# Sums of squares of keys and queries: one four-pass product, or two one-pass products of high and low parts

## The chip, the cores and the metric

The kernel runs on one core of one Trainium2 chip. The metric is the device time of one launch in microseconds (us). The engines are TensorE (PE, with PEld for its weight loads), VectorE (DVE), ScalarE (ACT), GpSimd (POOL) and SyncE (SP), which issues the DMAs of the stage that matters here.

## The reference, cut to what matters

The program is one layer of a bidirectional encoder on two requests of 256 tokens (512 tokens in all, width 1024). One combined projection feeds two mixers, then come a merge, an expert layer and a gated addition. The change touches one place, the normalisation of the queries and keys of the gated-delta mixer:

```python
def l2norm(t):
    return t * lax.rsqrt(jnp.sum(t * t, axis=-1, keepdims=True) + EPS)

qkv = jax.nn.silu(centred_depthwise_conv(qkv, conv_w).astype(f32))
q, k, v = jnp.split(qkv, 3, axis=-1)
q, k, v = l2norm(heads(q)), l2norm(heads(k)), heads(v)   # 8 heads of 128 channels
```

So there are 16 sums of squares (8 heads of keys and 8 of queries), each over the 128 channels of a head, for every one of the 512 tokens.

## The kernel before, in words

The change lies in `project_stage`, the first stage. It computes 40 tiles of channels, each of 128 channels (partitions) by 512 tokens. Tile t is the product of a 1024 x 128 slice of the weights with the normalised tokens; eight steps over the 1024 inputs are accumulated in PSUM bank t % 4. The numbers are float32, but TensorE is to run in its one-pass mode (fp32r), so every operand is split into a high part (rounded to fp32r) and a low part (the rest), and each step is three products: high by high, high by low, low by high (`products`, L174 to L183). A tile is thus 24 matmuls of 512 columns.

Weights come in chunks of two tiles (256 columns), in two slots. For chunk c ScalarE writes the high part (`split(c)`, L543, one instruction of 128 x 2048), and GpSimd the low part (`w - high`, L458, 128 x 2048, released by the semaphore `high`, signals `low`). SyncE loads chunk c + 2 into the slot once `low` of chunk c is there.

The order of each engine is written out by hand, in one loop over t:

- TensorE: `tile_product(t)`; then, for the head whose tile is t - 2 (`LAG = 2`), the sum of squares at L515; then, in some iterations, the products that spread the norms over the partitions (L490) and four transposes of a finished tile (L534). It waits in this order, so a wait at L515 holds everything behind it.
- ScalarE: `copies(t - 1)` (L568), then the centre tap of the convolution from the bank (L585, releases VectorE), then, in iterations of odd t only, `split(t // 2 + 2)`, and then `silu(t - 1)`, which holds SiLU (L555) and, if the tile is a head, its square (L561).
- VectorE: the three other taps (L681), which free the bank, and what belongs to the norms (L652, L664, L667).
- GpSimd: for c from 1 to 19, wait for `high` of chunk c, then the low part of that chunk (L458). Since chunk c is split in iteration t = 2c - 3 of ScalarE, GpSimd begins on it after the product of tile 2c - 3.

The tiles of the keys are t = 8 to 15, those of the queries t = 24 to 31. Their sums of squares are therefore made in iterations 10 to 17 and 26 to 33 of TensorE. The square of a head is a plain float32 tile `s2` (two slots, `SQUARED = 2`). The sum over the 128 channels is a matmul with a selector: `strip` holds ones in one column and zeros elsewhere, and a window of 128 columns of it puts head j in row j of bank 4. Both operands are plain float32, and TensorE takes such a product in several passes. When all 8 are there, ScalarE takes the root.

Of the kernel before, what the change touches and what calls it, by code (L numbers as in the profile page):

```python
# [7 lines left out]
ACT = mybir.ActivationFunctionType  # L8
AX = mybir.AxisListType
F32 = mybir.dt.float32  # L10
F32R = mybir.dt.float32r
U32 = mybir.dt.uint32

P = 128
SEQS = 2
L = 256
T = SEQS * L
# [99 lines left out]
def bits32(x):  # L117

    return x.bitcast(F32)
# [8 lines left out]
AT_XT, AT_OG, AT_CH, AT_WORK, AT_END = 57.25, 73.25, 89.25, 169.25, 222.5  # L128
# [57 lines left out]
def sq(m, name):  # L186
    return m.sq[:, SQUARES.index(name), :]
# [138 lines left out]
def project_stage(nc, m):  # L326
# [10 lines left out]
    NH = GDN_H  # L337
    SQUARED = 2
# [5 lines left out]
    small_r, w_r, split_r = m.region(AT_XT, AT_OG), m.region(AT_OG, AT_CH), m.region(AT_WORK, AT_END - 4.25)  # L344
# [3 lines left out]
    wsh, wsl = small_r.take("w_small_high", [P, KT, 64], F32R), small_r.take("w_small_low", [P, KT, 64], F32R)  # L348
    tab = small_r.take("a_coefficients", [P, 48])
    small_t = small_r.take("small_t", [64, T])  # L350
    s2 = split_r.take("squares_of", [P, SQUARED, T])
    wh, wl = split_r.take("w_high", [P, 2, KT, CC], F32R), split_r.take("w_low", [P, 2, KT, CC], F32R)
    norms = split_r.take("norms_of", [P, T])
    norms_h, norms_l = (split_r.take(f"norms_{x}", [P, T], F32R) for x in ("high", "low"))
    strip = split_r.take("column_strip", [P, NH - 1 + P])
    rows = split_r.take("row_selectors", [P, NH, P], F32R)
    w_in = [m.sem(f"w_slot{j}_loaded") for j in range(2)]
    part_in = [m.sem(f"w_first{h}_loaded") for h in range(2)]
# [8 lines left out]
    squared, summed, rooted, inverted, spread, scaled = (  # L367
        m.sem(x) for x in ("qk_squared", "qk_summed", "qk_rooted", "qk_inverted", "qk_spread", "qk_scaled"))
    split_h, split_l = m.sem("norms_high_done"), m.sem("norms_low_done")
    made, zeroed = m.sem("selectors_made"), m.sem("strip_zeroed")  # L370
    turned, copied = m.sem("turned"), [m.sem(f"turned_copied_{x}") for x in ("act", "dve")]
    par = m.colp[:, COL_CONV:COL_MIX].rearrange("p (c k) -> p c k", k=5)
# [12 lines left out]
    def turns_behind(t):  # L385

        for n, first in enumerate((CH_X + 6, CH_V + 6, CH_V + 14)):
            if first <= t < first + 8:
                return [8 * n + t - first]
        return []  # L390
# [6 lines left out]
    def head_of(t):  # L397

        for n, c in enumerate(FIRST):
            if c <= t < c + NH:  # L400
                return n * NH + t - c
        return None
# [7 lines left out]
    def spread_bank(n):  # L410
        return 5 if n < NH else 4 + n % 2

    with nc.Block() as block:
# [30 lines left out]
        @block.gpsimd  # L444
        def _(pool):
            pool.memset(m.eps[:, :], EPS)
            pool.memset(strip[:, :], 0.0).then_inc(zeroed, 1)
            pool.wait_ge(zeroed, 1)
            pool.memset(strip[:, NH - 1:NH], 1.0).then_inc(made, 1)
            for h in range(2):  # L450
                ks = slice(h * HALF, (h + 1) * HALF)
                pool.wait_ge(part_high, h + 1)
                pool.tensor_tensor(wl[:, 0, ks, :], w[:, 0, ks, :], bits32(wh[:, 0, ks, :]), ALU.subtract).then_inc(part_low, 1)
            pool.wait_ge(small_high, 1)
            pool.tensor_tensor(wsl[:, :, :], ws[:, :, :], bits32(wsh[:, :, :]), ALU.subtract).then_inc(small_low, 1)
            for c in range(1, CHUNKS):
                pool.wait_ge(high, c)
                pool.tensor_tensor(wl[:, c % 2, :, :], w[:, c % 2, :, :], bits32(wh[:, c % 2, :, :]), ALU.subtract).then_inc(low, 1)  # L458
                if c == 4:
                    pool.wait_ge(eye_in, 16)  # L460
                    pool.tensor_copy(rows[:, :, :], sq(m, "eye")[:, 0:NH].unsqueeze(2).broadcast_to([P, NH, P])).then_inc(made, 1)

        @block.tensor
        def _(pe):
            def tile_product(t, ready=lambda k: None):
                j = (t // 2) % 2
                f = slice((t % 2) * P, (t % 2 + 1) * P)
                if t >= 2 and t % 2 == 0:
                    pe.wait_ge(low, t // 2)
                if t >= BANKS:  # L470
                    pe.wait_ge(conv, t - BANKS + 1)
                products(pe, m.ps[:, t % BANKS, :], [(wh[:, j, k, f], wl[:, j, k, f]) for k in range(KT)],
                         [(m.nh[:, k, :], m.nl[:, k, :]) for k in range(KT)], ready).then_inc(prod, 1)

            def first(k):
                pe.wait_ge(norm.out_done, k + 1)
                if k % HALF == 0:
                    pe.wait_ge(part_low, k // HALF + 1)

            def spreads(t):  # L480
                for n in spreads_behind(t):
                    if n == 0:
                        pe.wait_ge(made, 2)
                        pe.wait_ge(act_small, 1)
                    if n % NH == 0:
                        pe.wait_ge(split_l, n // NH + 1)
                    if n >= 1:
                        pe.wait_ge(scaled, n if n <= NH else n - 1)
                    for last, part in enumerate((norms_h, norms_l)):
                        ins = pe.matmul(m.ps[:, spread_bank(n), :], rows[:, n % NH, :], part[:, :], start=last == 0, stop=last == 1)  # L490
                    ins.then_inc(spread, 1)

            pe.wait_ge(eye_in, 16)
            norm.pe(pe)
            for t in range(N_CONV):
                tile_product(t, first if t == 0 else lambda k: None)
                if t == 1:
                    pe.wait_ge(small_low, 1)
                    products(pe, m.ps[0:64, 6, :], [(wsh[:, k, :], wsl[:, k, :]) for k in range(KT)],
                             [(m.nh[:, k, :], m.nl[:, k, :]) for k in range(KT)]).then_inc(small_prod, 1)  # L500
                if t == 2:
                    pe.wait_ge(small_staged, 1)
                    for tt in range(TT):
                        last = pe.transpose(m.ps[:, 7, tt * 64:(tt + 1) * 64], small_t[:, tt * P:(tt + 1) * P], sq(m, "eye")[0:64, 0:64])
                    last.then_inc(small_turned, 1)
                k = head_of(t - LAG)
                if k is not None:

                    if k == 0:
                        pe.wait_ge(made, 1)  # L510
                    if k == NH:
                        pe.wait_ge(rooted, 1)
                    pe.wait_ge(squared, k + 1)
                    j = k % NH
                    pe.matmul(m.ps[:, 4, :], strip[:, NH - 1 - j:NH - 1 - j + P], s2[:, k % SQUARED, :], start=j == 0,  # L515
                              stop=j == NH - 1).then_inc(summed, 1)
                if t == DECAYS_AT:
                    pe.wait_ge(const_in, 32)
                    pe.wait_ge(dve_small, 1)
                    g = m.decay[:, :, 32:48]  # L520
                    for n, mask in enumerate(("le", "ge", "gt", "lt")):
                        last = pe.matmul(m.ps[:, 5, n * 64:(n + 1) * 64], sq(m, mask), g, start=True, stop=True)
                    last.then_inc(gate_out, 1)
                spreads(t)
                for g in turns_behind(t):
                    base, _, half, tt = turn(g)
                    if base == CH_K:
                        pe.wait_ge(scaled, 4 * half + 4)
                    else:
                        pe.wait_ge(active, base + 4 * half + 4)  # L530
                    if g >= 2:
                        pe.wait_ge(copied[g % 2], g // 2)
                    for a in range(4):
                        last = pe.transpose(m.ps[:, 6 + g % 2, a * P:(a + 1) * P],  # L534
                                            m.ch[:, base + half * 4 + a, tt * P:(tt + 1) * P], sq(m, "eye"))
                    last.then_inc(turned, 1)
            spreads(N_CONV)

        @block.scalar
        def _(act):  # L540
# [11 lines left out]
            def silu(t):  # L552
                ct = m.ch[:, t, :]
                act.wait_ge(conv, t + 1)
                act.activation(ct, ct, ACT.Silu).then_inc(active, 1)  # L555
                k = head_of(t)
                if k is not None:
                    act.wait_ge(active, t + 1)
                    if k >= SQUARED:
                        act.wait_ge(summed, k - SQUARED + 1)  # L560
                    act.activation(s2[:, k % SQUARED, :], ct, ACT.Square).then_inc(squared, 1)  # L561

            def copies(t):
                for g in turns_behind(t):
# [1956 lines left out]
```

## Time and profile before

| | us |
|---|---|
| median of 3 runs | 2315.92 (2315.01 to 2317.77) |
| the profiled execution's own time | 2317.16 |
| its span in the trace | 2315.4 |

| engine | busy us | share of the span |
|---|---|---|
| PE | 2249.6 | 97% |
| PEld | 1876.4 | 81% |
| DVE | 1487.1 | 64% |
| POOL | 1113.4 | 48% |
| ACT | 910.1 | 39% |

The mean granted clock of TensorE was 0.991 of full speed. The span covers all but 1.8 us of the execution's own time. Matmuls are pipelined: a row gives the time from the start of one to its end, and the next one starts well before that end. So the pace of TensorE is read from the distance between starts, and not from durations. `project_stage` fills about the first 277 us of the span.

### The profile page before, as it was taken

To read this page: it belongs to the slowest core of one execution; us is meant where nothing else is said; L and a number is where in the kernel's file an instruction comes from. 1 tells how busy PE (TensorE), PEld (TensorE's weight loads), DVE (VectorE), ACT (ScalarE), POOL (GpSimd) and SP (SyncE) were. 2 spreads that over 40 slices of the span, in tenths; PEclk is the share of its full clock that TensorE was granted. 3 is DMA by queue.
4 is the path that set the end of the run, shared out by engine and by line. 5 is a ranking of instruction groups with operands and counts; after the bars stand their busy time and mean duration, and the time that the engine had idled before them with its cause. 6 is when DMAs were issued, how large, how long until landed. Compare 5 with 4: busy or idle time off the path is not lost.

```text
span 2315.4 us, 31018 instructions
## 1 busy us (share of the span) xinstructions
PE 2249.6 (97%) x10876; PEld 1876.4 (81%) x10876; DVE 1487.1 (64%) x3499; ACT 910.1 (39%) x1449; POOL 1113.4 (48%) x886
## 2 busy tenths in 40 slices
PE   8999899999979999999999999999999999999998
PEld 6787688888868888888888888888888888888886
DVE  4544566567645344048888888884238887878783
ACT  6454465344424333233333333333323333333343
POOL 3433232445424334325666666666627767565510
PEclk9999999999989999999999999999999999999999
DMA  4222011244334333224444444446569999999940
GB/s 169 87 77 85 16 55 46 94 136 136 122 118 164 99 120 128 73 74 148 140 149 142 145 150 142 144 150 214 173 228 338 380 374 376 344 364 344 364 175 37
DMA packets 160321, 394.71 MB, mean 170 GB/s; under 512 B 27376, under 2 KB 93168, under 8 KB 149872
## 3 DMA queue, kind: packets, MB, share of 16 engines
q1 hardware_dynamic: 125424, 326.32, 40.6%
q0 software_dynamic: 34816, 67.41, 7.9%
q8 instruction: 38, 0.62, 0.1%
q14 instruction: 43, 0.35, 0.0%
HBM read 328.45 MB, written 65.21 MB: 170 GB/s over the span
## 4 chain that ended last, share of the span: by engine, by line
PE 69%; DVE 1%; ACT 1%; issue 0%; DMA 0%; DVEq 0%
PE ps L1324 13%; PE ps L180 11%; PE ps L182 11%; PE ps L181 11%; PE ps L2387 8%; PE ps L2386 8%; PE ps L2385 8%; PE ps L1658 1%; PE ps L2437 1%; PE ps L1407 0%; PE ps L2415 0%; ACT ffn_norm_scaled_sb L1549 0%; DMA merge_slots_sb<-w_gates 0%; DVE h_sb L1367 0%; PE ps L1591 0%
## 5 line engine op out<-in xcount | busy, mean ns | idle before, releaser
L1906 POOL DMA_INDIRECT g_dense<-up_gates_summed_sb,up_gate_at_sb x384 | 421.6, 1098 | 264.8 <-issue 220.8
L180 PE MATMUL ps<-n_high_sb,up_u_high_sb 128*128 128x512 f32 x1024 | 398.4, 389 | 0.0
L182 PE MATMUL ps<-n_high_sb,up_u_low_sb 128*128 128x512 f32 x1024 | 398.4, 389 | 0.0
L181 PE MATMUL ps<-n_low_sb,up_u_high_sb 128*128 128x512 f32 x1024 | 398.3, 389 | 0.0
L2385 PE MATMUL ps<-down_v_high_sb,down_w_high_sb 128*128 128x512 f32 x768 | 298.8, 389 | 0.0
L2387 PE MATMUL ps<-down_v_high_sb,down_w_low_sb 128*128 128x512 f32 x768 | 298.8, 389 | 0.0
L2386 PE MATMUL ps<-down_v_low_sb,down_w_high_sb 128*128 128x512 f32 x768 | 298.8, 389 | 0.0
L1749 DVE TENSOR_TENSOR up_u_low_sb<-up_u_sb,up_u_high_sb 128x1024 fp32r<-128x1024 f32 x128 | 156.5, 1224 | 139.8 <-ACT up_u_high_sb L1925 115.4
L2305 ACT ACTIVATE down_v_high_sb<-down_v_sb 128x1024 fp32r<-128x1024 f32 x120 | 125.8, 1048 | 305.7 <-PE ps L2387 284.5
L2127 POOL DMA_INDIRECT expert_rows_sb<-expert_v,chosen_expert_sb x128 | 164.5, 1285 | 148.8 <-issue 56.2
L1937 ACT ACTIVATE up_gelu_sb<-ps 128x512 f32<-128x512 f32 x128 | 76.6, 598 | 404.4 <-PE ps L182 305.9
L182 PEld LDWEIGHTS ps<-n_high_sb,up_u_low_sb 128*128 128x128 f32 x1024 | 192.2, 188 | 40.0
L181 PEld LDWEIGHTS ps<-n_low_sb,up_u_high_sb 128*128 128x128 f32 x1024 | 192.2, 188 | 39.9
L180 PEld LDWEIGHTS ps<-n_high_sb,up_u_high_sb 128*128 128x128 f32 x1024 | 192.2, 188 | 39.9
L2159 DVE TENSOR_TENSOR down_v_low_sb<-down_v_sb,down_v_high_sb 128x1024 fp32r<-128x1024 f32 x124 | 151.2, 1219 | 79.3 <-ACT down_v_high_sb L2305 59.8
L2117 POOL DMA_INDIRECT down_picked_gelu_sb<-a_dense,chosen_gelu_at_sb x128 | 145.4, 1136 | 71.3 <-issue 71.3
L2386 PEld LDWEIGHTS ps<-down_v_low_sb,down_w_high_sb 128*128 128x128 f32 x768 | 144.1, 188 | 30.0
L2385 PEld LDWEIGHTS ps<-down_v_high_sb,down_w_high_sb 128*128 128x128 f32 x768 | 144.1, 188 | 29.9
L2387 PEld LDWEIGHTS ps<-down_v_high_sb,down_w_low_sb 128*128 128x128 f32 x768 | 144.1, 188 | 29.9
L681 DVE SCALAR_TENSOR_TENSOR channels_sb<-ps,column_params_sb,channels_sb 128x510 f32<-128x510 f32 (+1 forms) x120 | 89.3, 747 | 117.5 <-ACT channels_sb L585 114.6
L1292 POOL TENSOR_TENSOR merge_low_sb<-merge_slots_sb,merge_high_sb 128x2048 fp32r<-128x2048 f32 x19 | 88.5, 4658 | 155.3 <-ACT merge_high_sb L1280 155.3
L458 POOL TENSOR_TENSOR w_low_sb<-w_slots_sb,w_high_sb 128x2048 fp32r<-128x2048 f32 x19 | 87.5, 4608 | 142.8 <-ACT w_high_sb L543 142.8
(353 smaller groups left out, 4619.8 us busy)
## 6 DMA issues: line engine op xcount, KB each, us to landing
up_u_sb<-expert_u SPq DMA_DIRECT2D x128, 512.0 KB
down_v_sb<-expert_v SPq DMA_DIRECT2D x32, 2048.0 KB
a_dense<-up_gelu_sb SPq DMA_DIRECT2D x128, 256.0 KB
g_dense<-nought_sb SPq DMA_DIRECT2D x8, 3072.0 KB, 10.8
down_gelu_sb<-a_dense SPq DMA_DIRECT2D x32, 768.0 KB
down_gates_sb<-g_dense SPq DMA_DIRECT2D x32, 768.0 KB
w_slots_sb<-w_conv SPq DMA_DIRECT2D x19, 1024.0 KB, 4.8
query_slots_sb<-peer_query SPq DMA_DIRECT2D x8, 1024.0 KB, 6.0
```

The lines of the kernel that those rows point to most:

```text
L180: pe.matmul(out, ah, bh, start=k == 0, stop=False)
L181: pe.matmul(out, ah, bl, start=False, stop=False)
L182: last = pe.matmul(out, al, bh, start=False, stop=k == n - 1)
L1324: last = pe.matmul(m.ps[:, banks + f, :], a[u], b[v], start=kt == 0 and n == 0, stop=kt == KT - 1 and n == 2)
L1749: dve.tensor_tensor(ul[:, n, :, :], u[:, n, :, :], bits32(uh[:, n, :, :]), ALU.subtract).then_inc(low, 1)
L1906: pool.indirect_dma_start(cells, at, summed[:, tt, k:k + 1], None).then_inc(stored[tt], 16)
L2117: pool.indirect_dma_start(picked[:, u, k:k + 1], None, gelus, at).then_inc(gelu_in[n % 2], 16)
L2127: pool.indirect_dma_start(m.rows[:, s, :], None, experts, at).then_inc(row_in[s], 16)
L2159: dve.tensor_tensor(vl[b][:, j, :], v[:, b, j, :], bits32(vh[b][:, j, :]), ALU.subtract).then_inc(v_low, 1)
L2385: pe.matmul(m.ps[:, q, :], wh[b][:, j, t], vh[b][:, j, c], start=start, stop=False)
L2386: pe.matmul(m.ps[:, q, :], wh[b][:, j, t], vl[b][:, j, c], start=False, stop=False)
L2387: return pe.matmul(m.ps[:, q, :], wl[b][:, j, t], vh[b][:, j, c], start=False, stop=stop)
```

## The change

The product of the float32 square is replaced by two fp32r products. ScalarE, right after the square, writes its high part `s2_high` with a copy (in `silu`, two more lines). GpSimd writes the low part over the square itself (`s2_low` lies at the same address as `s2`), in a new function `squares_low`, which it calls in its loop over chunks behind the low part of the weights: after chunk c come the heads of tiles 2c - 4 and 2c - 3. TensorE no longer waits for `squared` but for the new semaphore `squared_l`. The selector `strip` becomes fp32r.

```diff
+    s2_low = m.region(AT_WORK, AT_WORK + 4).take("squares_low", [P, SQUARED, T], F32R)
     s2 = split_r.take("squares_of", [P, SQUARED, T])
+    s2_high = m.h_region().take("squares_high", [P, SQUARED, T], F32R)
...
-    strip = split_r.take("column_strip", [P, NH - 1 + P])
+    strip = split_r.take("column_strip", [P, NH - 1 + P + 25], F32R)
...
+            def squares_low(k):
+                pool.wait_ge(squared_h, k + 1)
+                j = k % SQUARED
+                pool.tensor_tensor(s2_low[:, j, :], s2[:, j, :], bits32(s2_high[:, j, :]), ALU.subtract).then_inc(squared_l, 1)
+
             for c in range(1, CHUNKS):
                 pool.wait_ge(high, c)
                 pool.tensor_tensor(wl[:, c % 2, :, :], w[:, c % 2, :, :], bits32(wh[:, c % 2, :, :]), ALU.subtract).then_inc(low, 1)
+                for t in (2 * c - 4, 2 * c - 3):
+                    k = head_of(t)
+                    if k is not None:
+                        squares_low(k)
...
-                    pe.wait_ge(squared, k + 1)
+                    pe.wait_ge(squared_l, k + 1)
                     j = k % NH
-                    pe.matmul(m.ps[:, 4, :], strip[:, NH - 1 - j:NH - 1 - j + P], s2[:, k % SQUARED, :], start=j == 0,
-                              stop=j == NH - 1).then_inc(summed, 1)
+                    column = strip[:, NH - 1 - j:NH - 1 - j + P]
+                    pe.matmul(m.ps[:, 4, :], column, s2_high[:, k % SQUARED, :], start=j == 0, stop=False)
+                    pe.matmul(m.ps[:, 4, :], column, s2_low[:, k % SQUARED, :], start=False, stop=j == NH - 1).then_inc(summed, 1)
...
                     act.activation(s2[:, k % SQUARED, :], ct, ACT.Square).then_inc(squared, 1)
+                    act.wait_ge(squared, k + 1)
+                    act.activation(s2_high[:, k % SQUARED, :], s2[:, k % SQUARED, :], ACT.Copy).then_inc(squared_h, 1)
```

## Rows read from the trace of the kernel before

**Rows 1.** The page: busy time, share, instructions; then the chain that ended last.

```profile
PE 2249.6 (97%) x10876; PEld 1876.4 (81%) x10876; DVE 1487.1 (64%) x3499; ACT 910.1 (39%) x1449; POOL 1113.4 (48%) x886
...
PE 69%; DVE 1%; ACT 1%; issue 0%; DMA 0%; DVEq 0%
```

**Rows 2.** Stretch view: from:to us, PE, PEld, DVE, ACT, POOL busy, clock, DMA.

```profile
30.00:260.00 230.00, 230.00 (x1035) 183.90 (x1034) 117.26 (x152) 111.23 (x139) 84.06 (x19) 1.00 0.23 77
```

**Rows 3.** Groups by line and form, first 420 us: busy, mean ns, idle before.

```profile
L515 PE MATMUL ps<-squares_of_sb,column_strip_sb 128*128 128x512 f32 x32 | 16.3, 591 | 0.0
```

**Rows 4.** Timeline (start us, us, engine, line): both kinds of product and their followers.

```profile
84.56 1.02 PE L515 MATMUL ps<-squares_of_sb,column_strip_sb 128*128 128x512 f32 x2
...
85.41 0.60 PE L534 MATMUL ps<-squares_sb,channels_sb 128*128 128x128 f32 x4
...
160.19 0.39 PE L490 MATMUL ps<-norms_high_sb,row_selectors_sb 128*128 128x512 f32 x1
...
160.65 0.60 PE L534 MATMUL ps<-squares_sb,channels_sb 128*128 128x128 f32 x4
```

**Rows 5.** Timeline of POOL in the two stretches with heads, in brackets idle before.

```profile
81.48 4.59 POOL L458 TENSOR_TENSOR w_low_sb<-w_slots_sb,w_high_sb 128x2048 fp32r<-128x2048 f32 x1 [4.26 <-ACT w_high_sb L543]
94.20 4.60 POOL L458 TENSOR_TENSOR w_low_sb<-w_slots_sb,w_high_sb 128x2048 fp32r<-128x2048 f32 x1 [8.13 <-ACT w_high_sb L543]
...
120.85 4.59 POOL L458 TENSOR_TENSOR w_low_sb<-w_slots_sb,w_high_sb 128x2048 fp32r<-128x2048 f32 x1 [8.53 <-ACT w_high_sb L543]
...
182.19 4.60 POOL L458 TENSOR_TENSOR w_low_sb<-w_slots_sb,w_high_sb 128x2048 fp32r<-128x2048 f32 x1 [8.15 <-ACT w_high_sb L543]
195.80 4.61 POOL L458 TENSOR_TENSOR w_low_sb<-w_slots_sb,w_high_sb 128x2048 fp32r<-128x2048 f32 x1 [9.01 <-ACT w_high_sb L543]
```

**Rows 6.** Timeline of PE: sums of squares in iterations 12, 16, 26 and 28.

```profile
98.09 1.02 PE L515 MATMUL ps<-squares_of_sb,column_strip_sb 128*128 128x512 f32 x2
...
124.74 0.59 PE L515 MATMUL ps<-squares_of_sb,column_strip_sb 128*128 128x512 f32 x1
...
185.70 1.02 PE L515 MATMUL ps<-squares_of_sb,column_strip_sb 128*128 128x512 f32 x2
...
200.16 1.02 PE L515 MATMUL ps<-squares_of_sb,column_strip_sb 128*128 128x512 f32 x2
```

**Rows 7.** Timeline of ACT: squares of the heads of tiles 8 and 9.

```profile
81.96 0.63 ACT L561 ACTIVATE squares_of_sb<-channels_sb 128x512 f32<-128x512 f32 x1
...
86.08 0.63 ACT L561 ACTIVATE squares_of_sb<-channels_sb 128x512 f32<-128x512 f32 x1
```

**Rows 8.** Timeline of POOL: a subtraction of 512 columns, then what follows.

```profile
22.00 1.30 POOL L455 TENSOR_TENSOR w_small_low_sb<-w_small_sb,w_small_high_sb 128x512 fp32r<-128x512 f32 x1 [4.67 <-ACT w_small_high_sb L573]
23.26 4.61 POOL L458 TENSOR_TENSOR w_low_sb<-w_slots_sb,w_high_sb 128x2048 fp32r<-128x2048 f32 x1
```

**Rows 9.** Timeline: TensorE starts again after an idle time; POOL beside a busy DVE.

```profile
276.26 0.50 PE L490 MATMUL ps<-norms_high_sb,row_selectors_sb 128*128 128x512 f32 x1 [2.89 <-DVE channels_sb L652]
...
280.56 3.58 PE L850 MATMUL ps<-channels_sb 128*128 128x256 f32 x8 [2.61 <-DVEq L891]
...
286.05 3.02 POOL L837 TENSOR_TENSOR decay_steps_high_sb<-decay_high_sb,squares_sb 128x512 fp32r<-128x512 f32 x2 [1.77 <-PE ps L870]
...
288.23 0.50 PE L755 MATMUL ps<-n_high_sb,ssd_gate_high_sb 128*128 128x512 f32 x1 [2.26 <-DVE ssd_gate_low_sb L740]
```

**Rows 10.** Stretch view again, around those idle times and the next stage's start.

```profile
274.00:278.00 4.00, 1.70 (x4) 0.68 (x4) 3.42 (x7) 0.63 (x1) 0.00 (x0) 0.88 0.00 0
278.00:284.00 6.00, 3.44 (x9) 2.82 (x10) 2.25 (x8) 4.24 (x16) 3.85 (x4) 0.51 0.31 89
284.00:290.00 6.00, 3.74 (x17) 2.78 (x16) 3.60 (x3) 5.97 (x14) 3.31 (x3) 1.00 0.05 12
...
412.00:416.00 4.00, 0.84 (x2) 0.78 (x3) 0.88 (x2) 2.08 (x7) 2.18 (x4) 0.69 0.34 97
416.00:420.00 4.00, 4.00 (x11) 3.10 (x11) 0.00 (x0) 0.87 (x3) 2.45 (x5) 0.50 0.45 132
```

More of the change, by code:

```diff
@@ L369, in project_stage @@
     split_h, split_l = m.sem("norms_high_done"), m.sem("norms_low_done")
+    squared_h, squared_l = m.sem("qk_squares_high"), m.sem("qk_squares_low")
     made, zeroed = m.sem("selectors_made"), m.sem("strip_zeroed")
@@ L446, in _ @@
             pool.memset(m.eps[:, :], EPS)
-            pool.memset(strip[:, :], 0.0).then_inc(zeroed, 1)
+            pool.memset(bits32(strip[:, :]), 0.0).then_inc(zeroed, 1)
             pool.wait_ge(zeroed, 1)
-            pool.memset(strip[:, NH - 1:NH], 1.0).then_inc(made, 1)
+            pool.memset(bits32(strip[:, NH - 1:NH]), 1.0).then_inc(made, 1)
             for h in range(2):
```

## The prediction

> **What bounds the kernel now.** I read the page first: TensorE is busy for 97% of the span, and the chain of waits runs over TensorE almost alone [rows 1]. For the stage of the change, the view by stretch is the one to look at: from 30 to 260 us TensorE is busy for 230.00 of 230 us, at full clock [rows 2]. No engine's wait shows up in it. So every 0.1 us less on TensorE here is 0.1 us less in the whole, and every wait of TensorE is paid in full. ScalarE (111 us) and GpSimd (84 us) have much idle time in the same stretch. But an average says nothing on whether GpSimd is free at the moment when TensorE wants the low part. For that I read the timeline, engine by engine, around the sums of squares.
>
> **What the change removes.** 16 float32 products (32 records of 591 ns, two for each product) [rows 3]. Their price is the distance between starts: a sum of squares starts at 84.56 and the transposes behind it at 85.41, so 0.85 us. Two one-pass products of the same size, those that spread the norms, start at 160.19, and the transposes behind them at 160.65: 0.46 us [rows 4]. The saving is 0.39 us each, 16 x 0.39 = 6.2 us if nothing is late. The weight loads ahead of both kinds lie under the matmuls before them.
>
> **What it adds on ScalarE.** 16 copies of 128 x 512. The square, an instruction of the same shape, takes 0.63 us [rows 7]; I take 0.6 to 0.7 us with the wait for the square. In an odd iteration the copy stands behind the split of the weights and not before it, so no split is delayed, and ScalarE is then done before the next tile's product ends. Cost 0, covered by ScalarE's idle time ahead of each centre tap; without that cover it would be 16 x 0.7 = 11 us.
>
> **What it adds on GpSimd, and where it stands.** 16 subtractions of 128 x 512. The same operation on the same shape took 1.30 us, and the next instruction started 1.26 us after it [rows 8]. The Trainium skill (GPSIMD Engine Reference, "3.1 Elementwise — side-by-side cycle accounting") gives about 2.6 cycles per element at 1.2 GHz for a two-input operation, which would be an estimated 1.1 us here; the sum below would then be about 1.5 us smaller. I go by the row.
>
> The point is the place in the queue. After chunk c GpSimd takes the heads of tiles 2c - 4 and 2c - 3. It begins chunk c after ScalarE's split, which follows the product of tile 2c - 3, and is busy with it for 4.6 us. TensorE wants the head of tile 2c - 4 right behind its next product, that of tile 2c - 2. Take the first one: chunk 6 is in work from 81.48 to 86.07 [rows 5]. The square of tile 8 starts at 81.96 and is over at 82.6, its high part at about 83.3 [rows 7]; GpSimd can't begin on it before 86.0. TensorE stood at this product at 84.56 [rows 4]. So the low part is late for every head of an even tile, 8 of 16.
>
> For heads of odd tiles it is in time. The square of tile 9 ends at 86.7 [rows 7], its high part at 87.4; GpSimd is through with the even head by then or nearly, and ends at about 88.7, while TensorE wants it only after a further tile's product, over 6 us behind the even one. The low part of the weights doesn't become late: chunk 6 is ready at 86.07 and first used by tile 12, after the product of tile 11, and GpSimd's queue has 4 to 9 us idle ahead of each chunk, in which the odd head's subtraction falls. VectorE frees its banks while TensorE waits; nothing else is behind.
>
> **The sum.** TensorE starts again at: end of L458, plus 1.25 us (the subtraction starts 0.05 us before that end, as in rows 8, and takes 1.30), plus 0.15 us for the semaphore and the refilling of the array. That is the end of L458 + 1.40 us, with bounds of 1.2 (a quarter of L458, 1.15 us, from rows 5, and nearly nothing for the restart) and 1.65 (half of the two L837, 1.5 us, from rows 9, and 0.15). Against the old starts [rows 4 to 6]:
>
> - iteration 10: 86.07 + 1.40 = 87.47, was 84.56: 2.91 later
> - iteration 12: 98.80 + 1.40 = 100.20, was 98.09: 2.11; iterations 14, 30 and 32 repeat it within 0.03 us
> - iteration 16: 125.44 + 1.40 = 126.84. The row at 124.74 is the second record of the product, so its start was 124.74 - 0.43 = 124.31: 2.53
> - iteration 26: 186.79 + 1.40 = 188.19, was 185.70: 2.49
> - iteration 28: 200.41 + 1.40 = 201.81, was 200.16: 1.65
>
> Total 2.91 + 4 x 2.1 + 2.53 + 2.49 + 1.65 = 18.0 us. GpSimd's start hangs on the odd tile's product, which ends before the odd head's sum; so the old distance counts whole, and the 0.39 us saved on the six odd heads with an even head behind them are swallowed: TensorE only arrives earlier at its wait. What is kept: 8 even heads and the last head of each group, 10 x 0.39 = 3.9 us. Net of stalls and products: +14.1 us, with the bounds of the restart 8 x (-0.2 to +0.25), so 12.5 to 16.1.
>
> **The clock.** As the profile would show it, from the end of the last product to the restart, TensorE is idle for about 2.75 us at iterations 10 and 16, 2.3 at five others and 1.9 at one (the distance above, plus the 0.39 from the odd head where there is one, less 0.16 by which a matmul's record outlasts the next one's start). What rows show of such idle times: after 2.26 us the granted clock stayed at 1.00, that is 2.4 GHz; after 2.89 us, with little work behind it, it fell to the lower level of 1.2 GHz (0.88 in the mean of 274 to 278 us, then 0.51); and it fell at the start of the next stage, 0.69 and then 0.50 [rows 9, 10]. My idle times lie between. The price of a fall: from 280.56 to 284 us TensorE worked at the low level, 3.4 us, half of it lost, 1.7 us; from 416 to 420 the whole 4 us, 2.0 us, and the stretch begins before 416. I take 2.0 us, with bounds of 1.7 and 2.6. I put one fall each to the two long idle times, as they are within 0.15 us of the one that was followed by a fall, and none to the six others: +4 us. Bounds: 0 falls, 0 us; 8 falls, 8 x 2.0 = 16 us. The Trainium skill (TensorE: Matmul & The Clock Gate, "HAM oscillation — how this bites in real kernels") says that idle time between bursts of matmuls in a loop brings the clock down to half in every pass, anew each time. Taken literally it gives the 8 falls; the row with 2.26 us speaks against that for short idle times.
>
> **Forecast.** +14.1 + 4 = +18.1 us, all in the first stage. Against the profiled execution's own time, 2317.16 + 18.1 = 2335.3; that execution is 1.2 us above the median of the runs, so the forecast for a median is 2334.0 us, 0.8% slower.
>
> **Rivals.**
>
> - A, the clock falls in all or nearly all eight waits: +14.1 + 16 = +30 us, 2346. For it: the row with 2.89 us. Against: the one with 2.26, to which six of eight are nearer, and that each wait is followed by 10 us of dense matmuls.
> - B, GpSimd's subtraction is slowed by VectorE. In rows 9 two L837 take 3.02 us together where two at 1.26 would be 2.5 us, with VectorE at work on operands in SBUF; up to 0.7 us more for one, 8 x 0.7 = +5.6, so +24 us, 2340. Against: L458 takes 4.59 to 4.61 us each time [rows 5], although VectorE's taps run beside it, and these read one operand from PSUM.
> - C, the other side: the low part comes in time, and the saving stands: -6.2 us, 2309.7. The mechanism would be that GpSimd reaches the even head before TensorE does. It decides at the moment of TensorE's arrival: 84.56 less the 1.4 us, so GpSimd would have to leave L458 by 83.2 and not at 86.07. Only an order in which the square's low part passes the weights', or a split 2.9 us earlier, would bring that. Nothing in the rows speaks for it; TensorE's arrival doesn't move relative to ScalarE's split, as both follow the same product.
> - D, the waits are partly made up elsewhere (the low stretches of the clock at the two stage starts in rows 10 shift or vanish, or a bank wait that the trace hides goes): +5 to +11 us, 2324.
>
> **How the numbers follow.** Forecast (with 0 to 4 falls of the clock: +14 to +22): 0.62. A: 0.17. B: 0.07. D: 0.08. C: 0.03; no change, within it: 0.03. The range goes from 2326, 2 us below the lower bound of the restart without a fall (+12.5, 2328.4), to 2346, that of A. A measurement of this kernel tells about 0.2% (4.6 us) from no change. Faster by more than that 0.03, within it 0.04, slower 0.93.
>
> **What would show it.** Right: the waits of TensorE list the first new product 8 times behind GpSimd's new line, 2 to 3 us each, about 19 us idle in all; the new products start 0.23 us apart; the new subtraction is 1.3 us and follows L458 without a gap for even tiles, and ScalarE for odd ones; the granted clock has a dip behind iterations 10 and 16. Wrong: fewer than 8 waits or waits below 1.5 us (the place in the queue misread), 16 waits (odd heads late as well), the clock at 1.00 through the stage (then +14), or below 1.00 behind each wait (then A).

## The result, and the profile after

The changed kernel takes 2336.39 us (median of 6 runs, 2334.55 to 2339.52), against 2316.12 us of the kernel before in the same comparison: a ratio of 1.0087, 95% interval 1.0074 to 1.0100, 20.3 us slower. The forecast was 2334.0 us, with a range of 2326 to 2346.

The profile's page for the changed kernel shows TensorE with as much busy time as before [rows 1] on a span that is 17.3 us longer; ScalarE gained 16 instructions and 9.9 us. TensorE's busy time hides the change: the products that it saves and the slow stretches shown below offset each other in it.

```profile
span 2332.7 us, 31050 instructions
...
PE 2249.1 (96%) x10876; PEld 1878.9 (81%) x10876; DVE 1487.7 (64%) x3499; ACT 920.0 (39%) x1465; POOL 1111.3 (48%) x902
```

The view of waits of TensorE from 30 to 300 us (engine, what waited, for whom: us in all, times, longest) had nothing in it before the wait at 276 us in the kernel before [rows 2, 9]. Now it begins with this:

```profile
PE ps L528 <- POOL squares_low_sb L462: 18.2, 8, 2.7
PE ps L502 <- DVE channels_sb L667: 2.9, 1, 2.9
```

L528 is the first of the two new products, L462 GpSimd's new subtraction, L466 is what was L458. The timeline at iteration 12 shows how it comes about; it answers to the 98.09 in rows 6 and to the 94.20 in rows 5:

```profile
97.30 4.59 POOL L466 TENSOR_TENSOR w_low_sb<-w_slots_sb,w_high_sb 128x2048 fp32r<-128x2048 f32 x1 [8.04 <-ACT w_high_sb L556]
101.86 1.27 POOL L462 TENSOR_TENSOR squares_low_sb<-squares_of_sb,squares_high_sb 128x512 fp32r<-128x512 f32 x1
...
103.18 0.50 PE L528 MATMUL ps<-squares_high_sb,column_strip_sb 128*128 128x512 f32 x1 [2.21 <-POOL squares_low_sb L462]
...
103.52 0.39 PE L529 MATMUL ps<-squares_low_sb,column_strip_sb 128*128 128x512 f32 x1
...
103.71 1.28 POOL L462 TENSOR_TENSOR squares_low_sb<-squares_of_sb,squares_high_sb 128x512 fp32r<-128x512 f32 x1 [0.58 <-ACT squares_high_sb L576]
103.75 0.61 PE L547 MATMUL ps<-squares_sb,channels_sb 128*128 128x128 f32 x4
```

The reader sees the subtraction of the even head start 0.03 us before the end of the weights' low part, with no idle time, since its input had long been there; TensorE, idle for 2.21 us, goes on 0.05 us after the subtraction's end. The second subtraction, that of the odd head, waits for ScalarE (0.58 us), is over at 104.99 and is wanted only at 111.24. The two new products and the transposes start at 103.18, 103.52 and 103.75: 0.57 us, of which 0.11 is the start after the idle time; without one it is 0.46 us.

The eight waits are 2.73, 2.21, 2.20, 2.65 us (keys) and 2.27, 1.76, 2.20, 2.18 us (queries). Behind some of them the clock falls. The view by stretch (from:to, its length, busy times, then the granted clock), of 7.5 us from half a microsecond ahead of the restart, for the second, the fourth and the sixth wait:

```profile
102.68:110.18 7.50, 7.00 (x26) 5.66 (x27) 1.42 (x2) 1.51 (x3) 1.72 (x2) 0.77 0.42 140
135.88:143.38 7.50, 7.00 (x31) 5.79 (x32) 0.98 (x2) 1.26 (x3) 1.75 (x2) 1.00 0.40 140
216.37:223.87 7.50, 7.00 (x33) 5.81 (x34) 2.44 (x4) 1.94 (x4) 1.74 (x2) 1.00 0.43 140
```

A mean clock of 0.77 in 7.5 us is 0.23 x 7.5 = 1.7 us lost, all of it with TensorE at work: part of the stretch ran at 1.2 GHz and the rest at 2.4 GHz. That happened behind the second, third, fifth and seventh wait.

**Where the 20 us went.** The last wait of the stage, on VectorE's scaling, ended at 276.26 before [rows 9] and at 297.23 after, 21.0 us later. 0.5 us of it is older than the change: GpSimd's chunk ahead of the first head starts at 82.02, where it was 81.48 [rows 5]. So the stage is 20.4 us longer. Four falls of the clock are 4 x 1.7 = 6.9 us; 13.5 us are waits less savings.

Behind the stage this one execution won 3.7 us back, in several small steps, and so the two spans differ by 17.3 us only. The two largest steps lie where the clock fell in the kernel before and less or not at all in the changed one. The same view, first of the kernel before:

```profile
433.00:439.00 6.00, 5.38 (x32) 5.27 (x33) 2.53 (x7) 2.50 (x6) 1.00 (x2) 0.72 0.00 0
687.00:697.00 10.00, 9.51 (x30) 7.61 (x31) 5.18 (x7) 6.59 (x7) 3.75 (x1) 0.68 0.64 218
```

and of the changed one, about 19 and 18 us later:

```profile
452.00:458.00 6.00, 5.04 (x42) 4.49 (x40) 4.05 (x11) 2.97 (x6) 1.90 (x4) 1.00 0.09 27
705.00:715.00 10.00, 9.48 (x36) 7.75 (x37) 4.60 (x6) 5.96 (x6) 3.04 (x1) 0.83 0.64 220
```

0.28 of 6 us and 0.15 of 10 us are 1.7 and 1.5 us. The distance between the kernels shows both: GpSimd's instruction at 433.65 comes 19.7 us later in the changed kernel (453.38), its next one at 438.73 only 18.1 us later (456.85), and VectorE's at 705.41 16.6 us later (721.98). It is scatter: from the last wait of the stage to the end of the span it took 2039.1 us before and 2035.5 here, and anything from 2034.9 to 2039.7 in the twelve traces of this document, whose programs are alike from there on. The median of the runs, 20.3 us, doesn't hold this luck.

### The profile page after: what moved, and what is told of

Read it like the earlier page. It is cut to its first block, busy times and chain, and to the rows that moved or that the text cites. A ratio compares the mean times of both kernels' runs of the same rounds, so it can differ in the third digit from the quotient of the medians.

```text
span 2332.7 us, 31050 instructions
## 1 busy us (share of the span) xinstructions
PE 2249.1 (96%) x10876; PEld 1878.9 (81%) x10876; DVE 1487.7 (64%) x3499; ACT 920.0 (39%) x1465; POOL 1111.3 (48%) x902
## 4 chain that ended last, share of the span: by engine, by line
PE 67%; DVE 1%; DMA 1%; ACT 1%; issue 0%; POOL 0%; DVEq 0%; POOLq 0%
PE ps L1339 13%; PE ps L182 11%; PE ps L181 10%; PE ps L180 10%; PE ps L2400 7%; PE ps L2402 7%; PE ps L2401 7%; PE ps L1673 1%; PE ps L2452 1%; DMA down_picked_gelu_sb<-a_dense,chosen_gelu_at_sb 0%; DMA a_dense<-up_gelu_sb 0%; PE ps L1422 0%; PE ps L2430 0%; ACT ffn_norm_scaled_sb L1564 0%; POOL down_picked_gelu_sb L2132 0%
## 5 line engine op out<-in xcount | busy, mean ns | idle before, releaser
L1921 POOL DMA_INDIRECT g_dense<-up_gates_summed_sb,up_gate_at_sb x384 | 409.5, 1066 | 267.4 <-issue 223.5
L2142 POOL DMA_INDIRECT expert_rows_sb<-expert_v,chosen_expert_sb x128 | 153.8, 1201 | 166.4 <-DVE h_sb L2192 62.1
L466 POOL TENSOR_TENSOR w_low_sb<-w_slots_sb,w_high_sb 128x2048 fp32r<-128x2048 f32 x19 | 87.5, 4604 | 138.8 <-ACT w_high_sb L556 138.8
```

The costliest lines, as they stand in the source:

```text
L1921: pool.indirect_dma_start(cells, at, summed[:, tt, k:k + 1], None).then_inc(stored[tt], 16)
L2142: pool.indirect_dma_start(m.rows[:, s, :], None, experts, at).then_inc(row_in[s], 16)
```

## The experiments

The leading theory: the loss is GpSimd's order alone. The low part of an even head is queued behind 4.6 us of work on the weights, TensorE stands for it in program order, and the clock's falls come on top; the new products as such are a gain. The rivals: the added work slows what runs beside it; or it is the clock's doing in the main.

**The even head ahead of the weights (e1).** In GpSimd's loop:

```diff
+                if head_of(2 * c - 4) is not None:
+                    squares_low(head_of(2 * c - 4))
                 pool.wait_ge(high, c)
                 pool.tensor_tensor(wl[:, c % 2, :, :], ...).then_inc(low, 1)
-                for t in (2 * c - 4, 2 * c - 3):
-                    k = head_of(t)
-                    if k is not None:
-                        squares_low(k)
+                if head_of(2 * c - 3) is not None:
+                    squares_low(head_of(2 * c - 3))
```

> The changed kernel with GpSimd's order altered: the low part of the square of an even tile goes ahead of the low part of the weights of chunk c, that of the odd tile stays behind it. All work is kept. Theory 1 (the loss is the place in GpSimd's queue, the products themselves save 0.39 us each): the eight waits of TensorE go, at most 0.3 us is left in iterations 10 and 16, the clock stays at 1.00 in the stage, and the time is 6 us below the kernel before: 2310 us. Theory 2 (the loss is the added work as such, on ScalarE and GpSimd, which slows what runs beside it): still 12 to 20 us above before, 2328 to 2336. Theory 3 (the low part of the weights becomes the late one once it stands behind the square): waits at the first matmul of tiles 2c, 1 to 3 us each, 2315 to 2330.

Measured: 2310.08 us against 2315.62, ratio 0.9975 (0.9966 to 0.9984). Moving two lines is worth 26 us. The timeline at iteration 12:

```profile
95.64 0.63 ACT L576 ACTIVATE squares_high_sb<-squares_of_sb 128x512 fp32r<-128x512 f32 x1
96.35 1.29 POOL L462 TENSOR_TENSOR squares_low_sb<-squares_of_sb,squares_high_sb 128x512 fp32r<-128x512 f32 x1 [5.49 <-ACT squares_high_sb L576]
97.60 4.62 POOL L468 TENSOR_TENSOR w_low_sb<-w_slots_sb,w_high_sb 128x2048 fp32r<-128x2048 f32 x1
...
98.02 0.39 PE L528 MATMUL ps<-squares_high_sb,column_strip_sb 128*128 128x512 f32 x1
98.25 0.39 PE L529 MATMUL ps<-squares_low_sb,column_strip_sb 128*128 128x512 f32 x1
```

The subtraction is now over at 97.64 and TensorE comes at 98.02, with 0.4 us in hand; for the first head, in iteration 10, it just missed (over at 85.05, TensorE was idle for 0.06 us). The two products are 0.23 us apart. From 80 to 260 us TensorE was busy for 179.94 of 180 us at full clock, so the low part of the weights, now ready at 102.22 and not at 98.80, 3.4 us later, was not late either. The rivals "added work as such" and "weights late" are out: every added instruction is still there.

**TensorE asks one tile later (e2).**

```diff
-    LAG = 2
+    LAG = 3
```

> The changed kernel with LAG = 3 in place of 2: TensorE asks for each sum of squares one tile later, GpSimd's order is as in the changed kernel. Theory 1: no wait on GpSimd is left, the products save 6.2 us; the norms of the queries come one tile later, so two more spreading products with their scalings stand behind the last tile, 1.5 to 2.5 us more: 2311 to 2313 us. Theory 2 (the added work as such): 2328 to 2336.

Measured: 2310.62 us, ratio 0.9978 (0.9969 to 0.9987), no wait on GpSimd. The same cure from the other end of the semaphore. The 1.2 us between it and what the saving alone would give (2309.4) lie within the interval, so the longer tail was not resolved.

**The saving without GpSimd (e3).**

```diff
-                for t in (2 * c - 4, 2 * c - 3):
-                    k = head_of(t)
-                    if k is not None:
-                        squares_low(k)
...
-                    pe.wait_ge(squared_l, k + 1)
+                    pe.wait_ge(squared_h, k + 1)
...
-                    pe.matmul(m.ps[:, 4, :], column, s2_low[:, k % SQUARED, :], ...)
+                    pe.matmul(m.ps[:, 4, :], column, s2_high[:, k % SQUARED, :], ...)
```

> GpSimd's 16 subtractions are left out, and the second product takes the high part again in place of the low part; TensorE waits for ScalarE's high part only. ScalarE's copies and the 32 one-pass products stay. Theory 1: the saving alone, 16 x 0.39 = 6.2 us below before, 2310 us, no wait at the sums. Theory 2 with its seat on ScalarE: above before. If the products save nothing: 2316 us.

Measured: 2309.63 us against 2315.62, ratio 0.9971 (0.9959 to 0.9983), 6.0 us less, with ScalarE's copies in place. TensorE was busy for 180.00 of 180 us from 80 to 260 us. The interval of the runs leaves 4 to 9 us for the saving; the traces say it more closely. From the start of GpSimd's chunk 6 to the end of the last wait of the stage it is 276.26 - 81.48 = 194.8 us before and 269.75 - 81.31 = 188.4 us here, 6.3 us less. So the saving is the forecast 6.2 us, and ScalarE's part costs nothing.

**The waits without the saving (e4).**

```diff
-                    pe.matmul(m.ps[:, 4, :], column, s2_high[:, k % SQUARED, :], start=j == 0, stop=False)
-                    pe.matmul(m.ps[:, 4, :], column, s2_low[:, k % SQUARED, :], start=False, stop=j == NH - 1).then_inc(summed, 1)
+                    pe.matmul(m.ps[:, 4, :], bits32(column), bits32(s2_high[:, k % SQUARED, :]), start=j == 0,
+                              stop=j == NH - 1).then_inc(summed, 1)
```

> The changed kernel, but with the one four-pass float32 product in place of the two one-pass ones, over the high part alone (the low part is made and waited for, and not added). It has the waits without the saving. Theory 1: TensorE restarts at the same distance from GpSimd's chunk, so the eight delays of the sum, 18.0 us, stay whole, plus 1.8 us for each fall of the clock; with four falls as in the changed kernel's profile 25 us above before, 2341; 18 to 32 us above is in line. Without the wait as the cause: 2316.

Measured: 2340.23 us against 2315.62, 24.6 us more by the medians; ratio 1.0097 (1.0081 to 1.0112). The waits on GpSimd and the clock behind the second of them:

```profile
PE ps L528 <- POOL squares_low_sb L462: 16.0, 8, 2.7
```

```profile
103.00:110.50 7.50, 7.01 (x24) 5.21 (x25) 1.74 (x3) 1.86 (x3) 1.71 (x2) 0.77 0.39 140
```

The idle time is 2.2 us less than in the changed kernel and the loss 4 us more. Both follow from the sum: six of the eight even heads come behind an odd one whose product is 0.39 us longer again, so TensorE arrives later by that (6 x 0.39 = 2.3) at a restart that has not moved; and the 3.9 us that the changed kernel keeps are gone. In numbers: the eight delays with the restart as measured, 17.4 us, and four falls of the clock in this trace, 6.9 us, are 24.3 us. The four runs lie far apart (2334.70 to 2343.11), so their median can't confirm this to less than some 4 us; the trace can. From chunk 6 to the last wait it is 301.24 - 81.92 = 219.3 us, 24.5 more than before. With e3 this gives the two halves of the change by the same measure, -6.3 and +24.5. Their sum, 18.2, is 2.2 us below the +20.4 of both together; by the theory it must be below, by the 2.3 us of the saving that vanish in the waits.

**ScalarE's square ahead of its split as well (e5, run twice; the second as e10).** On top of e1, in ScalarE's loop:

```diff
+                early = head_of(t - 1) is not None
+                if t and early:
+                    silu(t - 1)
                 if t % 2 == 1 and t // 2 + 2 < CHUNKS:
                     split(t // 2 + 2)
-                if t:
+                if t and not early:
                     silu(t - 1)
```

> As the kernel with the even head ahead of the weights on GpSimd, and on ScalarE too the SiLU, square and high part of a head go ahead of the split of the weights. Theory 1: as that kernel, 6 us below before (2310 us), with no wait left in iterations 10 and 16; the low part of the weights comes about as late as there. If ScalarE's 1.9 us split ahead of the square did not matter, the two are equal within 0.3 us. If the low part of the weights becomes late through this order, waits at the first matmul of tiles 2c and 2312 us or more.

> The kernel with the head ahead of the weights on both ScalarE and GpSimd, once more: 6.0 us below before, and no fall of the clock in the stage.

Measured: 2308.83 against 2314.69 us (ratio 0.9974, 0.9964 to 0.9983), and 2310.57 against 2316.99 us (0.9972, 0.9962 to 0.9983): 5.9 and 6.4 us below before, no wait in the sums, and the clock at 1.00 from 80 to 260 us in both traces. It can't be told from e1 by time; in its trace the subtraction of iteration 12 is over 2.2 us ahead of TensorE (93.70 + 1.30 against 97.17), where it was 0.4 us in e1, so it is the safer of the two. Any of e1, e2 and e5 beats both kernels.

**The subtraction on VectorE (e6).** Behind VectorE's taps of iteration t, for the head of tile t - 1 (the calls in GpSimd's loop are left out here):

```diff
+                k = head_of(t - 1)
+                if k is not None:
+                    dve.wait_ge(squared_h, k + 1)
+                    dve.tensor_tensor(s2_low[:, k % SQUARED, :], s2[:, k % SQUARED, :], bits32(s2_high[:, k % SQUARED, :]), ALU.subtract).then_inc(squared_l, 1)
```

> The changed kernel with the 16 subtractions on VectorE, behind its taps of the same iteration, and not on GpSimd. The square and its high part both lie in SBUF. Theory A (VectorE and GpSimd can't both read two operands there: VectorE's L667 takes 2.74 us beside GpSimd's L458, and 1.22 us is enough for twice its size elsewhere): for even tiles the subtraction ends with L458 or shortly behind it, 3 to 4 us instead of 0.7, TensorE waits about 1.2 us there eight times (+10 us, less 6.2 us saved): 2316 to 2322 us. Theory B (the engines don't hinder each other): 0.7 us each, no wait, 2310 us.

Measured: 2326.99 us against 2314.69, ratio 1.0053 (1.0038 to 1.0069), 12.3 us slower. The timeline of VectorE at iterations 11 and 12:

```profile
97.45 3.34 DVE L700 TENSOR_TENSOR squares_low_sb<-squares_of_sb,squares_high_sb 128x512 fp32r<-128x512 f32 x1 [1.33 <-ACT squares_high_sb L572]
100.71 0.68 DVE L658 COPY ssd_tokens_sb<-ps 128x512 f32<-128x512 f32 x1
101.31 2.30 DVE L692 SCALAR_TENSOR_TENSOR channels_sb<-ps,column_params_sb,channels_sb 128x508 f32<-128x508 f32 x3
103.53 0.68 DVE L700 TENSOR_TENSOR squares_low_sb<-squares_of_sb,squares_high_sb 128x512 fp32r<-128x512 f32 x1
```

The same instruction takes 0.68 us for the odd head and 3.34 us for the even one. In the same trace GpSimd's chunk runs from 95.65 to 100.24, and TensorE goes on at 100.84: the subtraction does its 0.6 us of work when GpSimd is through. This is what the Trainium skill states (SBUF — State Buffer, "SBUF: two separate sides"): a VectorE instruction with two operands in SBUF and a GpSimd instruction take the shared pair of ports for a whole instruction each, and the later one blocks; the trace agrees. The mechanism of theory A held, its price did not: I had taken the 6.2 us saving off eight waits, though 6 x 0.39 of it vanishes in them, and left the clock out. With the restart at 0.60 us behind the chunk instead of 1.40, 18.0 - 6.4 - 3.9 = 7.7 us, plus two falls of 1.7 in its trace, is 11.1 us. From chunk 6 to the last wait it is 288.88 - 81.07 = 207.8 us, 13.0 more than before. 0.9 of the rest are two new waits of TensorE on VectorE's scaling of the keys (0.41 us at 194.69, 0.46 at 211.97); 1 us stays unexplained. The waits on the subtraction here were 12.7 us in all, 1.6 us each and not 1.2.

**The changed kernel again, twice (e7, e9).**

> The changed kernel as it is, for a second trace. Theory 1: again eight waits of TensorE on GpSimd, 18.2 us in all and each within 0.1 us of the first trace. The number of falls of the clock behind them is not fixed by the program: between 2 and 6 where the first trace had four, each worth 1.7 to 1.8 us, and the end of the stage moves by just that.

> The changed kernel as it is, a third trace, on the same chip as the kernel with filled waits. Eight waits, 18.2 us in all; 3 to 5 falls of the clock behind them, at other iterations than in at least one of the two traces before; about 20 us above before.

Measured: 2336.19 against 2314.69 us (+21.5) and 2334.78 against 2316.99 (+17.8), ratios 1.0096 (1.0081 to 1.0112) and 1.0078 (1.0063 to 1.0094). The waits repeat within 0.03 us; their sums are 18.2 and 18.3 us. From chunk 6 to the last wait it is 216.8 us in both, 22.0 more than before and 1.6 more than in the first trace, for one fall more. The falls of the clock do not quite repeat. In the order of the eight waits, each lost 1.7 us (stretches of 7.5 us that average 0.77) or nothing:

| trace | 1st | 2nd | 3rd | 4th | 5th | 6th | 7th | 8th |
|---|---|---|---|---|---|---|---|---|
| idle, us | 2.73 | 2.21 | 2.20 | 2.65 | 2.27 | 1.76 | 2.20 | 2.18 |
| first | - | fell | fell | - | fell | - | fell | - |
| second (e7) | - | fell | fell | fell | fell | - | - | fell |
| third (e9) | - | fell | fell | fell | fell | - | - | fell |

The fourth wait in the third trace, of the same length (2.66 us) as in the first, where the clock stayed:

```profile
135.06:142.56 7.50, 7.00 (x24) 5.64 (x25) 0.97 (x2) 0.49 (x1) 1.74 (x2) 0.77 0.41 140
```

**The waits filled with matmuls (e8).** Ahead of the wait, in iterations 10, 12, 14 and 16:

```diff
+                    if k < NH and k % 2 == 0:
+                        for _ in range(9):
+                            pe.matmul(m.ps[:, 5, :], wh[:, (t // 2) % 2, 0, 0:P], m.nh[:, 0, :], start=True, stop=True)
                     pe.wait_ge(squared_l, k + 1)
```

> The changed kernel, with 9 matmuls of 512 columns into an unused bank (their result is never read) ahead of the wait of each even head of the keys, iterations 10, 12, 14 and 16. 9 x 0.227 = 2.04 us, which fits into waits of 2.3 to 2.9 us. Theory C (the clock's falls are brought by TensorE standing still, and each costs 1.7 us): TensorE restarts at the same distance from GpSimd's chunk, idle time there falls from 9.8 to about 1.7 us, the clock stays at 1.00 behind these four waits, and of the four or five falls only those of the queries' waits are left; the whole is 3 to 5 us shorter than the changed kernel, 2331 to 2333 us. Rival (the falls come from the pattern of other engines or from chance alone): as many falls as before, 2336 us, or more if the added matmuls delay the products behind them.

Measured: 2331.67 us, 3.1 us less than the changed kernel on the same chip (e9) and 4.7 less than its first median; ratio to before 1.0066 (1.0050 to 1.0081). The interval overlaps with e9's, so the time alone decides little; the trace does more. First the filled wait of iteration 12, then the stretches behind it and behind the unfilled seventh wait:

```profile
100.37 2.20 PE L527 MATMUL ps<-n_high_sb,w_high_sb 128*128 128x512 f32 x9
102.78 0.50 PE L531 MATMUL ps<-squares_high_sb,column_strip_sb 128*128 128x512 f32 x1 [0.22 <-POOL squares_low_sb L462]
```

```profile
102.28:109.78 7.50, 7.28 (x35) 5.77 (x34) 1.38 (x2) 1.80 (x4) 1.73 (x2) 1.00 0.42 142
226.92:234.42 7.50, 7.00 (x26) 5.61 (x27) 1.43 (x2) 1.53 (x3) 1.73 (x2) 0.77 0.41 142
```

GpSimd is as late as ever, but the clock stays at 1.00 behind all four filled waits, two of which (the second and third) were followed by a fall in each of the three traces of the changed kernel. Of the queries' four, unfilled, one was followed by a fall. In the trace the whole is 6.4 us shorter than e9's (2331.09 against 2337.48), about what four falls fewer are worth. But the fifth wait, unfilled and as long as ever (2.29 us), was spared here too, though it was followed by a fall in all three traces before. So this one trace agrees with the filling as the cause and doesn't show it. What is shown is the other side: in the traces of e1, e2, e3, e5 and e10, where TensorE doesn't stand still, the clock never falls between 80 and 260 us.

## Why the prediction was right, and where it was wrong

- **TensorE as the bound.** Right: its waits and its saved work both went into the time whole (e3, e4).
- **The saving of 0.39 us for each product.** Right: 16 x 0.39 = 6.2 against 6.0 us by the runs of e3 and 6.3 by its trace.
- **ScalarE for nothing.** Right: e3 holds all 16 copies (0.63 us each) and gains the whole saving.
- **GpSimd's subtraction.** 1.28 us, taken as 1.30 from rows 8. The estimate of 1.1 us worked out from the Trainium skill (GPSIMD Engine Reference, "3.1 Elementwise — side-by-side cycle accounting") was too short, by 0.2 us each; the row was the better guide. Rival B, VectorE slowing the subtraction, did not come about: the 16 took 1.27 to 1.30 us.
- **The place in the queue: eight even heads late, eight odd ones in time.** Right; 18.2 us of idle time against about 19. e1 and e2 prove the cause from either side.
- **The restart at the end of L458 plus 1.40 us.** Measured plus 1.28 to 1.38. The semaphore takes 0.05 us and not 0.15, so the waits and products give +13.5 us and not +14.1.
- **The clock.** This step failed in two of its terms. I put the falls to the two longest waits, taking the idle time's length as what decides, from the two rows around it (2.26 us no fall, 2.89 us a fall) [rows 9, 10]. The runs show falls behind waits of 2.2 us in all three traces, behind two of 1.8 us in e4 (at 103.49 and 120.77) and one of 1.58 us in e6 (at 193.59, with 0.41 us more at 194.69), and none behind the longest, 2.73 us, ever. The number was 4, 5 and 5 instead of 2, the price 1.7 us instead of 2.0: 6.9 to 8.6 us in place of 4. The errors in the restart (-0.6) and here (+2.9 with four falls) give 2.3 of the 2.4 us by which the forecast was too low; the first error hid a part of the second. Rival A, a fall behind nearly every wait, did not come about: three to four of eight were spared, the first and the sixth (2.73 and 1.76 us) each time. The prediction read its eight falls out of the Trainium skill (TensorE: Matmul & The Clock Gate, "HAM oscillation — how this bites in real kernels") taken literally; the loop worked out there waits about 3 to 5 us for its data in every pass, longer than any of these eight waits, so it did not promise eight falls here.
- **Rival D** (part of it made up later) did happen in the profiled execution, 3.7 us, as scatter beside the other terms; it was luck and not a part of the change, and the median hardly shows it.
- **Rival C**, the saving untouched, failed here for the stated reason, and its condition is what e1 builds: the order in which the square's low part passes the weights'.

What stays open is what decides behind which waits the clock falls. It isn't the wait's length alone. Five of the eight waits behaved alike in all three traces of the changed kernel, the other three did not. No fall was seen in the stage without an idle TensorE ahead of it; that filling the wait is enough to prevent it is not shown.

## What to carry to other kernels

When work is handed to an engine with idle time, ask in which place of its queue it lands: an engine busy for a good third of the stage is still busy for 4.6 us just when the small job is wanted, and the bound engine waits it out, eight times here. A saving on the bound engine that lies ahead of such a wait is swallowed by it, so count only the savings between the last wait and the end, and those behind each wait. Where the long job ahead has slack (here the weights' low part, wanted 6 us later), let the short urgent one pass it, or ask for its result one step later; that turned +20 us into -6 us.

## What the runs showed of the hardware that was not expected

Idle times of TensorE of 1.8 us (e4) were followed by a stretch at 1.2 GHz that cost 1.7 us, about as much as the wait itself, while the longest, the 2.7 us of the changed kernel's first wait, never was. Filling the idle time with matmuls whose result nobody reads went with a clock at full in the one trace taken of it, and was free, as TensorE had to wait anyway; that it is the cause is not shown. And the same subtraction on VectorE took 0.68 us when GpSimd was idle and 3.32 to 3.35 us when it started 1.8 us into one of GpSimd's 4.6 us subtractions, eight times each, while GpSimd's own kept its 4.6 us.
